# Squares and sums of the dilated queries and keys on ScalarE, in pieces of 128 columns

**Profiler page.** The page is one execution under the profiler, slowest core; times in us unless marked ns, Lnnn a source line. Parts: engine busy times, 40 slices in busy tenths (PEclk is TensorE's granted clock), DMA queues, the critical chain, the costliest instruction groups (busy, mean ns, idle before and its releaser), DMA issues.

```text
span 2577.4 us, 36835 instructions
## 1 busy us (share of the span) xinstructions
PE 2569.2 (100%) x14577; PEld 2255.8 (88%) x14577; DVE 1936.7 (75%) x2430; ACT 1120.5 (43%) x1369; POOL 128.3 (5%) x199
## 2 busy tenths in 40 slices
PE   9999999999999999999999999999999999999999
PEld 7999988888888888999989999888888888889998
DVE  8877866886776679777788777677867766797776
ACT  5433444445555234333443334444455542343332
POOL 1111000110001000000000000011100000000000
PEclk9999999999999999999999999999999999999999
DMA  5433245545443433333223332454554434333331
GB/s 183 149 124 119 66 142 192 174 159 175 138 138 115 163 101 120 101 103 98 99 83 123 98 98 74 174 177 147 172 155 138 138 126 153 115 115 98 102 107 53
DMA packets 201202, 328.98 MB, mean 128 GB/s; under 512 B 15572, under 2 KB 122497, under 8 KB 200525
## 3 DMA queue, kind: packets, MB, share of 16 engines
q1 hardware_dynamic: 186312, 286.35, 34.8%
q0 software_dynamic: 14112, 36.50, 3.9%
q10 hardware_dynamic: 646, 4.31, 0.4%
HBM read 289.11 MB, written 42.64 MB: 129 GB/s over the span
## 4 chain that ended last, share of the span: by engine, by line
PE 99%; DVE 1%; ACT 0%; DMA 0%; issue 0%; ACTq 0%
PE proj L692 23%; PE proj L694 23%; PE proj L693 23%; PE acc L692 9%; PE acc L693 9%; PE acc L694 9%; PE acc L1062 1%; PE acc L988 0%; PE acc L1011 0%; PE acc L970 0%; PE acc L971 0%; PE acc L1001 0%; PE acc L972 0%; PE acc L1000 0%; PE acc L765 0%; PE acc L759 0%
## 5 line engine op out<-in xcount | busy, mean ns | idle before, releaser
L692 PE MATMUL proj<-h_hi,ring_hi 128*128 128x256 f32 (+1 forms) x1632 | 553.4, 339 | 0.9 <-DVE h_lo L1788 0.8
L694 PE MATMUL proj<-h_hi,ring_lo 128*128 128x256 f32 (+1 forms) x1632 | 544.6, 334 | 0.0
L693 PE MATMUL proj<-h_lo,ring_hi 128*128 128x256 f32 (+1 forms) x1632 | 543.7, 333 | 0.0
L692 PE MATMUL proj<-y_hi,ring_hi 128*128 128x256 f32 (+1 forms) x1472 | 450.5, 306 | 0.0
L694 PE MATMUL proj<-y_hi,ring_lo 128*128 128x256 f32 (+1 forms) x1472 | 450.5, 306 | 0.0
L693 PE MATMUL proj<-y_lo,ring_hi 128*128 128x256 f32 (+1 forms) x1472 | 450.5, 306 | 0.0
L1262 ACT ACTIVATE ring_hi<-raw 128x1024 fp32r<-128x1024 f32 (+1 forms) x175 | 209.9, 1203 | 360.7 <-PE acc L694 194.6
L694 PEld LDWEIGHTS proj<-h_hi,ring_lo 128*128 128x128 f32 x1632 | 309.9, 190 | 31.2
L692 PEld LDWEIGHTS proj<-h_hi,ring_hi 128*128 128x128 f32 x1632 | 310.3, 190 | 30.3 <-DVE ring_lo L2569 1.2
L693 PEld LDWEIGHTS proj<-h_lo,ring_hi 128*128 128x128 f32 x1632 | 310.4, 190 | 27.5
L694 PEld LDWEIGHTS proj<-y_hi,ring_lo 128*128 128x128 f32 x1472 | 281.2, 191 | 12.5
(11 more groups left out here) (335 smaller groups left out, 4310.5 us busy)
## 6 DMA issues: line engine op xcount, KB each, us to landing
raw<-in_w_in SPq DMA_DIRECT2D x120, 512.0 KB, 4.7
raw<-in_ffn_gate SPq DMA_DIRECT2D x88, 512.0 KB, 3.7
raw<-in_ffn_up SPq DMA_DIRECT2D x88, 512.0 KB, 4.3
raw<-in_ffn_down SPq DMA_DIRECT2D x56, 512.0 KB, 4.4
qkv_d<-work POOLq DMA_DIRECT2D x72, 256.0 KB, 2.6
work<-in_ffn_down SPq DMA_DIRECT2D x32, 512.0 KB, 5.7
xs<-qkv_d SPq DMA_DIRECT2D x24, 512.0 KB, 6.3
xs<-in_w_in SPq DMA_DIRECT2D x16, 512.0 KB, 5.2
```

The costliest lines, as they stand in the source:

```text
L692: pe.matmul(o, s_hi, m_hi, start=start, stop=False, skip_group_check=onto)
L693: pe.matmul(o, s_hi, m_lo, start=False, stop=False, skip_group_check=onto)
L694: return pe.matmul(o, s_lo, m_hi, start=False, stop=stop, skip_group_check=onto)
```

**Timings so far.**

| what | before |
|---|---|
| median of 3 runs | 2579.38 us (2579.22 to 2579.46) |
| profiled execution: its own time | 2579.25 us |
| profiled execution: its span | 2577.4 us |
| TensorE matmul (PE) busy | 2569.2 us, 100% of the span |
| VectorE (DVE) busy | 1936.7 us, 75% |
| ScalarE (ACT) busy | 1120.5 us, 43% |
| granted TensorE clock, mean | 1.0 of full |
| chain of work that ended last | PE 99%, DVE 1% |

**Reference program.**

```python
def rmsnorm(x, g):
    x32 = x.astype(jnp.float32)
    r = lax.rsqrt(jnp.mean(x32 * x32, axis=-1, keepdims=True) + EPS)
    return (x32 * r * g).astype(x.dtype)

def dilated_attention(q, k, v, q_norm, k_norm, rel_bias):
    ...
    qh = rmsnorm(heads(q), q_norm) * (DIL_DH ** -0.5)
    kh = rmsnorm(heads(k), k_norm)
    ...

def reference(x, ...):
    for l in range(DEPTH):
        x = x + 0.5 * swiglu(rmsnorm(x, norm_ffn1[l]), ...)
        ...
        y_ret = retention(rq, rk, rv, rg, ...) @ w_ret_o[l]
        y_dil = dilated_attention(dq, dk, dv, ...) @ w_dil_o[l]
        ...
```

**Change tried.** ScalarE squares 128 columns at a time and has the activation accumulate their sum into a column of `qk_ss`; VectorE's sums and their semaphore go. The next square into the same buffer waits for the earlier square, and from the second step on for the factors that read `qk_ss`.

```diff
             def qk_square(H, x):
                 act.wait_ge(qk_landed, 16 * DIL_GROUPS * (H + 1))
+                if H:
+                    act.wait_ge(qk_var, H)
                 if x >= 2:
-                    act.wait_ge(qk_reduced, 6 * H + x - 1)
-                act.activation(sq_out[H % RET_HEADS][x % 2], xs[:, x, :], ACT.Square).then_inc(qk_squared, 1)
+                    act.wait_ge(qk_squared, 6 * H + x - 1)
+                for b in range(NB):
+                    c = slice(b * P, (b + 1) * P)
+                    last = act.activation(sq_out[H % RET_HEADS][x % 2][:, c], xs[:, x, c], ACT.Square,
+                                          accum_out=qk_ss[:, x * NB + b:x * NB + b + 1])
+                last.then_inc(qk_squared, 1)
...
-            def qk_reduce(H, x):
-                dve.wait_ge(qk_squared, 6 * H + x + 1)
-                dve.tensor_reduce(qk_ss[:, x * NB:(x + 1) * NB], sq_out[H % RET_HEADS][x % 2].rearrange("p (b n) -> p b n", b=NB),
-                                  axis=AX.X, op=ALU.add).then_inc(qk_reduced, 1)
-
             def qk_factors(H):
-                dve.wait_ge(qk_reduced, 6 * H + 6)
+                dve.wait_ge(qk_squared, 6 * H + 6)
...
                     H = RET_HEADS * l
-                    for x in range(QK_BLOCKS):
-                        qk_reduce(H, x)
                     qk_factors(H)
...
                 ret_decay(H, 0)
-                reduce(0)
                 scores_lo(H, n, 0)
-                reduce(1)
                 ret_decay(H, 1)
-                reduce(2)
                 scores_lo(H, n, 1)
-                reduce(3)
...
                 ret_decay(H, 2)
-                reduce(4)
                 scores_lo(H, n, 2)
-                reduce(5)
                 split(at(4))
```

More of the change, by code:

```diff
@@ L341, in build @@
         qk_var, qk_newton = sem("qk_var"), sem("qk_newton")
-        qk_squared, qk_reduced, k_scaled, qk_turned, qk_ready = (
-            sem(k) for k in ("qk_squared", "qk_reduced", "k_scaled", "qk_turned", "qk_ready"))
+        qk_squared, k_scaled, qk_turned, qk_ready = (
+            sem(k) for k in ("qk_squared", "k_scaled", "qk_turned", "qk_ready"))
         dil_s, dil_biased, dil_max, dil_exp, dil_p = (
@@ L2363, in heads @@
                 more = n + 1 < RET_HEADS
-                def reduce(x):
-                    if more:
-                        qk_reduce(H + 1, x)
                 if n == 0:
```

**After the run.** The kernel now needs 0.55% more time.

The changed kernel took 2593.99 us (median of 6, 2592.27 to 2594.18), the kernel before 2579.3 us beside it: a ratio of 1.0055, with a 95% interval of 1.0044 to 1.0066. So it is slower by 14.7 us, the way that was forecast and half of the size: 2608 us had been forecast, and 2597 was the low end of the range.

A forecast was written before the change was run, and what follows sets the result against it. TensorE was taken as busy nearly the whole span, so only its added waits count: 4.8 us twice (9.6 us) plus 3.3 us six times (20 us), together about 29 us, giving 2608 us, range 2597 to 2617.

The forecast's parts named there:

- The forecast of where TensorE would wait: TensorE stalls at each layer's start, 4.8 us twice, and in the first three heads of a layer, 3.3 us six times.
- the price of a piece: On ScalarE, one 128-column square with its accumulator read takes 0.40 us, as the attention's exponentials do; a block about 1.6 us.
- the two terms of the sum: Stalls of TensorE: 9.6 us at the layers' starts and 20 us in the first three heads of each layer.
- ScalarE's gaps: In a layer's first three heads, about 2 us of ScalarE's idle gaps absorb part of some 6.3 us added.
- The rival named in the prediction: On ScalarE, accumulator reads overlap the next square: six blocks take 3.5 us, time stays 2579 us; chance within 0.2% 0.07.
- VectorE's relief: In a layer's first three heads, VectorE's saved sums don't help, as it waits for ScalarE there: nothing counted.

**Why the prediction was right in direction and twice too large.**

**The main cause of the loss of 14.7 us is the place of the longer squares in ScalarE's queue.** A block of squares takes 4 x 0.29 = 1.17 us in pieces, where a whole square took about 0.53 from start to start (two in 1.05 us). ScalarE was busy for only 43% of the span, but the squares stood right ahead of the high parts of weights and scores, from which VectorE makes the low parts that TensorE takes next. With the squares of a layer's start and the last two blocks of every step put behind those high parts, and at a layer's start VectorE's scale factors behind the low part of the weights, the kernel took 2578.76 us, as before the change (2579.38).

**The forecast of where TensorE would wait held.** It named the start of each layer's heads, twice, and the first three steps of each layer, six times. The trace after shows these eight waits, and no other new one. With the pieces at the layers' starts alone the kernel lost 6.0 us (2585.4), with the pieces in the other steps alone 8.5 us (2587.84): together 14.5 of the measured 14.7 us.

**The step that failed is the price of a piece.** The prediction took 0.40 us for a square of 128 columns and its read from the exponentials, which also accumulate over 128 columns; it measured 0.29 us. The exponentials read a bias for each partition as an operand, and the squares have constants. With such an operand put on the squares (a scale from a column of ones) they took 0.39 us, and the kernel 2611.36 us. That this lies so close to the 2608 forecast is in part luck: three falls of the clock, which the forecast didn't have, make some 4 to 5 us of it (an estimate, at the 1.4 to 1.8 us each that are worked out below). Without them about 27 us remain against the 29 forecast, so at that price the rest of the sum is nearly right. The trace of before gave a warning: copies of 128 x 512 from TensorE's output took 0.69 us with a scale for each partition and 0.60 us without (timeline of ScalarE, before; `gqs` is such a scale).

```profile
562.34 0.60 ACT L1574 ACTIVATE work<-acc 128x512 f32<-128x512 f32 x1 [2.12 <-PE acc L694]
...
583.71 0.69 ACT L1519 ACTIVATE xs<-acc,gqs 128x512 f32<-128x512 f32 x1 [1.67 <-PE acc L1062]
```

The Trainium skill, page ScalarE: Activation LUTs, section What ACT_TABLE_LOAD costs, states 186 ns and 0.833 ns for each column as the length of an instruction with constants, and about 93 ns more for each such operand: for 128 columns 293 and 386 ns by estimate. The traces agree: the squares' own lengths, without the reads, are 296 ns with constants and 391 ns with the operand in the median.

**What that did to the two terms of the sum.** At a layer's start 24 x 0.29 = 7.0 us took the place of 4.02, not 9.6; VectorE was 2.24 us late and not 4.8, and TensorE's stall was 2.3 us where 4.8 was forecast. In the steps 8.5 us were lost where 20 were forecast. Six blocks in pieces are 3.9 us longer there than six whole ones, where 6.3 was forecast (with a whole square read as 0.57 us in place of 0.53, which changes little). ScalarE's gaps, put at about 2 us, took up 2.1 of it in a layer's first step and 1.3 in the next two. The last low part of the scores then came 1.2 us later in the first step and 2.0 in the others, where 4.0 was forecast; 0.67 and 0.47 us of slack stood against that.

**One term was missing.** After a stall at a layer's start TensorE's granted clock fell to half in some executions, which cost 1.4 to 1.8 us each time (by the distance between clusters of times, 2584.1 and 2585.4 us with the pieces at the starts alone, 2592.3 and 2594.1 us for the change). The mean granted clock bears it out: 1.000 in the shorter cluster of each pair, 0.999 in the longer. The term adds time, where the price of a piece was set too high, and it is small beside that error.

**The rival named in the prediction**, that the reads of the accumulators hide behind the next square and the time stays, failed: a read added 0.09 us to each piece, and even without it four pieces of 0.20 us are longer than one whole square.

**VectorE's relief was put at nothing in the steps, and it was not nothing.** The prediction said that the saved sums don't help there, as VectorE waits for ScalarE: a second, smaller mistake. Before the change, the sum of the sixth block stood right ahead of the low part of the weights and held it up by 0.60 us; with it gone, that low part came only 1.16 us later in a layer's first step where ScalarE's split came 1.75 us later, and 2.0 against 2.6 us in the next two. So the relief kept some 0.6 us off each of the six stalls (an estimate from these times, not shown by a run). At a layer's start the prediction had counted such a gain, 0.8 us, and 0.7 was measured. Most of the 29.2 us of saved work became idle time, such as 7.95 us in one piece at the layer's start.

**What to carry to other kernels.**

Before work is moved to an engine that is idle half of the time, look at what stands behind it in that engine's queue: the price is the delay of the next thing that the bottleneck needs, less its slack, and 30 us of added work cost 14.7 us in one order and nothing in another. Four squares of 128 columns with their reads took 1.17 us where one of 512 took about 0.53, so a split is priced by the pieces and not by the columns. When an instruction is priced from a row of another one, match the operands too, not only the shape and the accumulation: 0.10 us on each of 192 pieces was 17 us, with the falls of the clock that the longer stalls brought. Work that is taken away counts too where it stood in the chain.

**What the runs showed of the hardware that was not expected.**

The granted clock of TensorE fell in some executions and not in others after the same stall. In one execution of the changed kernel TensorE had run at full clock, stood for 2.3 us, ran its first two products in 0.34 and 0.28 us and then dropped to a granted clock of 0.50 from about 581.4 to 584.7 us; in the second layer of that execution the same 2.3 us left the clock at 1.00. With the pieces at the layers' starts alone, ten executions lay at 2584.0, 2585.4 and 2586.9 us, which fits none, one and two falls of 1.4 us; the execution at 2584.14 us was traced and shows none, and the mean granted clock was 1.000 in the three shortest and 0.999 in the others, but whether one or two falls lie behind a 0.999 is inferred from the times. The stalls of at most 1.65 us in the steps brought no fall in the traced execution, and without the longer ones the times lay within 0.5 us. With the scale operand a stall of 1.81 us in a step was followed by a fall, and the others in the steps, of 1.6 us and less, were not. The Trainium skill, page TensorE: Matmul & The Clock Gate, section What's actually happening, names two states of this clock, 1.2 and 2.4 GHz; the windows of 0.50 and 1.00 agree.
